# One layer of an SSM and sparse-attention trunk on eight cores: the input b repeated in memory and each half loaded by one transfer of 128 partitions

**Profiler page.** How to read it: one execution, slowest core, us unless ns; L and a number is a source line. 1 busy time by engine, 2 the same in 40 slices (tenths; PEclk the granted TensorE clock), 3 DMA queues, 4 the chain that set the end, 5 groups by cost and what they waited for, 6 DMA issues and landing times.

```text
span 688.8 us, 8305 instructions; the slowest of 8 cores (683.8 to 688.8 us)
## 1 busy us (share of the span) xinstructions
PE 464.9 (68%) x3610; PEld 241.6 (35%) x3610; DVE 182.3 (26%) x276; ACT 108.3 (16%) x189; POOL 138.9 (20%) x142
## 2 busy tenths in 40 slices
PE   3997856669748888866656665665666766655665
PEld 2897855559735556221212211121221200000000
DVE  3973790599995440100000000000000000000000
ACT  4832370323401431200000000000000000000001
POOL 5881760796671110000000000000000000000000
PEclk9999958697987996875565555555555555555555
DMA  8976935979529999999999999999999999999995
GB/s 239 324 161 104 319 97 98 338 262 322 215 67 331 335 336 351 342 327 333 344 345 344 338 334 342 350 343 340 331 344 349 338 347 322 347 344 345 343 325 196
DMA packets 35588, 205.10 MB, mean 298 GB/s; under 512 B 3865, under 2 KB 10329, under 8 KB 11872
## 3 DMA queue, kind: packets, MB, share of 16 engines
q1 hardware_dynamic: 34640, 203.38, 89.8%
q10 hardware_dynamic: 688, 0.62, 0.5%
q0 software_dynamic: 224, 0.57, 0.3%
HBM read 203.58 MB, written 0.98 MB: 297 GB/s over the span
## 4 chain that ended last, share of the span: by engine, by line
DMA 57%; PE 10%; ACT 1%; DVE 1%; issue 1%; POOL 0%; SPq 0%; DVEq 0%; ACTq 0%
DMA ring<-stream 57%; PE ps L1159 10%; DVE kk L855 1%; PE ps L1162 0%; POOL w_lo L456 0%; ACT L828 0%; ACT vtok L624 0%; ACT w_hi L624 0%; ACT ptc L624 0%; SPq L369 0%; ACT pr L714 0%; DVE lg L855 0%; ACT junk L825 0%; DVE nmax L1021 0%; ACT pt L624 0%
## 5 line engine op out<-in xcount | busy, mean ns | idle before, releaser
L1159 PE MATMUL ps<-ring,h_t 128*32 128x256 f32 x1408 | 158.0, 598 | 96.6 <-DMA ring<-stream 95.5
L1159 PEld LDWEIGHTS ps<-ring,h_t 128*32 128x32 f32 x1408 | 51.4, 152 | 196.9 <-DMA ring<-stream 138.9
L1159 PE MATMUL ps<-ring,ff_t 128*32 128x512 f32 (+1 forms) x360 | 81.9, 1005 | 50.9 <-DMA ring<-stream 50.9
L1159 PE MATMUL ps<-h_parts,w_hi 128*128 128x256 f32 x512 | 75.9, 306 | 22.2 <-ACT w_hi L624 17.6
L1159 PEld LDWEIGHTS ps<-h_parts,w_hi 128*128 128x128 f32 x512 | 71.1, 212 | 24.5 <-issue 17.9
L855 DVE TENSOR_TENSOR ff<-ps,sg 128x128 f32<-128x128 f32 x11 | 3.2, 291 | 256.4 <-ACT sg L844 256.4
L855 DVE TENSOR_TENSOR w_lo<-ring,w_hi 128x1024 fp32r<-128x1024 f32 x31 | 46.4, 1505 | 45.5 <-ACT w_hi L624 45.3
L1159 PEld LDWEIGHTS ps<-ring,ff_t 128*32 128x32 f32 x360 | 9.4, 138 | 123.3 <-DMA ring<-stream 93.3
L624 ACT ACTIVATE w_hi<-ring 128x1024 fp32r<-128x1024 f32 x40 | 41.3, 1050 | 65.3 <-DMA ring<-stream 43.4
L844 ACT ACTIVATE sg<-ps 128x128 f32<-128x128 f32 x11 | 3.1, 277 | 252.5 <-PE ps L1159 252.5
L1159 PE MATMUL ps<-h_parts,w_lo 128*128 128x256 f32 x256 | 38.6, 297 | 0.2 <-DVE w_lo L855 0.2
(11 more groups left out here) (211 smaller groups left out, 406.6 us busy)
## 6 DMA issues: line engine op xcount, KB each, us to landing
ring<-stream SPq DMA_DIRECT2D x183, 1024.0 KB, 32.7
ring<-stream SPq DMA_DIRECT2D x6, 512.0 KB, 12.8
xt<-xt SPq DMA_DIRECT2D x4, 512.0 KB, 11.2
b_half<-b SPq DMA_DIRECT2D x2, 1024.0 KB
f_half<-f_turn SPq DMA_DIRECT2D x16, 128.0 KB, 8.4
bias_copies<-bias_sb ACTq DMA_DIRECT2D x1, 576.0 KB, 8.2
c_sb<-c SPq DMA_DIRECT2D x1, 512.0 KB, 14.0
bt<-bias_copies SPq DMA_DIRECT2D x4, 128.0 KB, 13.1
```

Source lines behind the costliest of these rows:

```text
L1159: return nc.tensor.matmul(o, a, b, start=start, stop=stop)
```

**Starting point.**

| what | value |
|---|---|
| three runs, device time | 689.6, 692.2, 693.26 us; median 692.2 us |
| the profiled execution: span of its slowest core (core 7) | 688.8 us |
| spans of the eight cores in it | 683.8 to 688.8 us |
| busy, share of the span | PE 68%, DVE 26%, ACT 16%, POOL 20% |
| bytes moved by that core's transfers | 205.10 MB, 298 GB/s on average |

**Reference program.**

```python
h = rms_norm(x, attn_norm)
u, q, kc, vc, ks, vs, kw, vw, gates = split(h @ w_in)
# s5_glu: 64 groups of 16 channels, 64 complex states each
bb_re = f_re * b_re - f_im * b_im          # f from a_re, a_im, log_dt
bb_im = f_re * b_im + f_im * b_re
bu = einsum('blgh,gph->blgp', u, bb)       # inputs of the states
x_states = associative_scan(a_bar, bu)     # along the tokens
y_ssm = GLU(gelu(Re(C x_states) + d * u))
y_nsa = sparse_attention(q, kc, vc, ks, vs, kw, vw, gates)
x = x + concat(y_ssm, y_nsa) @ w_out
x = x + swiglu(rms_norm(x, ffn_norm))      # 2048 -> 5632 -> 2048
out = rms_norm(x, final_norm)
```

**Change tried.** The host code repeats the 32 rows of each half four times, so that the input b has 2 x 128 rows of 2048 float32 (2 MB instead of 0.5 MB). `load_b` then reads 128 different rows with one plain transfer, where before its source was a pattern that reads the same 32 rows four times over (a step of 0, four times).

```diff
             def load_b(half):
-                of = bass.AP(b_in.tensor, half * 2 * H * HALF * 2 * NS,
-                             [[0, STEP], [HALF * 2 * NS, 2 * H], [1, HALF * 2 * NS]])
-                sp.dma_start(b_half[:].rearrange("p r i s -> p (r i s)"), of).then_inc(b_half_in, 16)
+
+                sp.dma_start(b_half[:].rearrange("p r i s -> p (r i s)"), b_in[half]).then_inc(b_half_in, 16)
...
     b = np.stack([a["ssm_b_re"][0], a["ssm_b_im"][0]])
-    b = b.reshape(2, 2, HALF, 2, NS, H).transpose(1, 3, 5, 2, 0, 4)
+    b = b.reshape(2, 2, HALF, 2, NS, H).transpose(1, 3, 5, 2, 0, 4).reshape(2, 1, 2 * H, HALF * 2 * NS)
+    b = np.broadcast_to(b, (2, STEP, 2 * H, HALF * 2 * NS)).reshape(2, P, HALF * 2 * NS)
```

**Effect.** The edit saved 3.5% of the run time.

The changed kernel takes 666.7 us (median of 4 runs, 665.25 to 669.5), the kernel before 691.9 beside it: a ratio of 0.9645, interval [0.9613, 0.9678], 25 us faster. The forecast was 661.5. The profiled execution's span is 664.9 us, 23.9 under that of before.

What follows compares the result with a forecast made beforehand. The weight stream bounds the last 480 us, starting with `y_t`; the waits ahead of `y_t` were to shrink by 28.2 + 2.5 = 30.7 us, from 692.2 to 661.5 us, own range 655 to 668, 8 in 10 range 652 to 673.

Steps and rivals of the forecast that it cites:

- four queues: Old load of b: outer count of 4 deals it to four of 16 queues for some 16 us, delaying everything issued behind.
- the 24 under which the prediction would have called itself wrong: Sign at `y_t`, the scan's output: moving by less than 24 us means a new wait in DVE's row, 110 to 178.
- Steps 1 to 3: PE and DVE up to states 3: u 7 ends at 69.9, `up` starts 9.6 us earlier, states 3 end 9.7 earlier.
- step 2: DVE's `up`: with kc 0 long there, starts at about 70.5, 9.6 us earlier; `up` and `du` end at 84.9.
- Step 4: vc 0's tile lands near 90, ahead of PE at 104.2; the 12.98 us wait goes, vc 0 ends at 110.0.
- Step 5: DVE's keep of vc 0 comes at 110.2, 28.2 us earlier, and this shift goes through to `y_t`.
- Step 6: POOL's third product starts at 86 or so, 37 us earlier; POOL's chain has room, no cost enters the sum.
- Step 7: DVE's powers no longer run beside POOL's last product: 2.5 us gained, bounds 0 and 6.
- nothing: Rival: load of b still on four queues, or different rows read more slowly; stays near 692 us; chance 0.03.
- More: Rival: POOL's products set DVE's stretch to `y_t`, so POOL's shift of 37 to 39 us goes through: 654; chance 0.10.
- Less: Rival: only PE's two stops and the slow restarts behind them go, 20.9 us: 671; chance 0.14.
- Slower: Rival: POOL and DVE take turns, POOL's 38 us of products delaying DVE's path, costing 10 us: 702; chance 0.03.

Runs made afterwards that it cites:

- e10: Changed kernel with each half's eight loads of f made one 128-row transfer of rows of b, f's values left out: 661.8 us, 0.9561 of the kernel before.
- e11: e5 with f's second half repeated sixteen times in memory by one transfer, then loaded as 128 plain rows: 664.2 us, 0.9595 of the kernel before.
- e1: Changed kernel's repeated rows with a row of padding behind each copy, so the outer count stays 4: 692.6 us, 1.0002 of the kernel before.
- e2: Kernel before, rows not repeated in memory, each half of b loaded by four plain transfers of 32 partitions: 669.4 us, 0.9667 of the kernel before.
- e5: Changed kernel with f stored so that each reading is one 8 KB run, not sixteen of 512 B: 669.2 us, 0.9638 of the kernel before.
- e9: e5 with each load of f filling every eighth partition instead of 16 neighbouring ones: 670.9 us, 0.9641 of the kernel before.
- e8: e5 with each load of f reading 16 different rows of b, f's values left out: 673.0 us, 0.9674 of the kernel before.
- e6: Kernel before, its old loads of b kept, with f stored in 8 KB runs: 702.8 us, 1.0120 of the kernel before.

**Why the prediction was right or wrong.**

The direction, the cause and the place where the gain becomes time were right: four queues, everything issued behind b held back, and the end following `y_t`. Of 30.7 us forecast, 24.2 came at `y_t`. That is 0.2 us over the 24 under which the prediction would have called itself wrong and sent the reader to DVE's row; what is new there, the low part at 112.11 and powers as long as before, comes from POOL's late product.

- **Steps 1 to 3 (PE up to states 3): the times right within 0.6 us from `up` on, in part by luck.** `up` starts at 71.06 (forecast 70.5), states 0 at 84.60 (84.0), and vc 0 follows states 3 at 104.54 (104.2). But PE had ended u 7 at 68.9 (69.9), and step 2 had kc 0's tile "long there": it came at 66.0, behind the slow f, and its two low parts still stood ahead of `up`. The two misses cancel.
- **Step 4 (vc 0's tile): its landing missed, its end held.** It lands at 101.0 and not near 90, behind the slow f, but still ahead of PE, and vc 0 ends at 110.5 (110.0).
- **Step 5 (the keep at 110.2, 28.2 us earlier): 24.5.** The step let the keep follow PE's end of vc 0 and left out what stands ahead of it on DVE: the low part of vc 1, whose high part stands on ACT behind the block of POOL's third product. It came at 113.94, 3.7 late.
- **Step 6 (does POOL keep up?): this is the step that failed.** "The third product starts at 86 or so", and "POOL's chain has room". I priced the eight loads of f at their issue, 0.5 us each, and gave "their data" next to nothing. POOL gets f 10 to 11 us behind the end of the last issue, at 130 to 154 GB/s with the engines busy throughout. So the first products ended at 82.6 and not by 79; the second b landed 5.7 us behind its issue and not 3.1; and the third product started at 99.04. POOL had no room; it was the bound. The rows for this were there: before, too, POOL's two waits were ended by f.
- **Step 7 (powers free of POOL's product, 2.5): nothing, by the same miss.** The powers take 13.2 us as before, since the product is still beside them. The mechanism fits and was sized too small: in e10 and e11, where the product is over in time, the powers take 9.7, and keep to `y_t` is 4.4 less than before.

The sum closes: 30.7 less 3.7 at the keep, less 2.5 and 0.3 behind it, is 24.2. The span shows 23.9 of it, and the medians 25.3, because before's profiled execution lies 3.1 us under its median and that of after 1.8. Both misses went the same way, to the end of the bounds that the prediction had set (step 7 down to 0, step 5 within 4), which is why 666.7 still lies inside 655 to 668; that one slow f was behind both was not foreseen. Had f come in time and nothing else moved, states 2 at 100.94 with the distances of e11 (9.6 and 65.8) would have given `y_t` at 176.3, against my 178; this is an estimate.

Of the rivals, "nothing" fell with e1 and e2. "More" missed in its time, 654, but had the mechanism: POOL's shift goes through, 24.5 us at the third product and 24.2 at `y_t`; only the shift was not 37, because of f. Its limit shows in e11, where the product is 32.1 us earlier than before and `y_t` 29.6, as PE takes over. "Less" is nearer in time (671, 4.3 us off) than the forecast (5.2), but not by its mechanism: only 0.3 us of the shift is given back behind the keep, where `y_t` follows at 70.5 and before at 70.2. "Slower" had its mechanism: in e5, e9 and e11 POOL's first products come 2 to 3 us earlier than in the changed kernel, and states 0 start 2.5 to 3.7 us later, with `up` at 76.99 in e11 against 71.06. The changed kernel has it on its own cores: on 0, 2 and 6 the first product starts 9 us before DVE's first powers (`pow_in`) are through, and states 0 at 86.3 to 89.0; on the five others, where it starts at most 2.7 us before their end, at 82.0 to 85.3. That POOL's products delay DVE's work ahead of `up` fits this, and was not tried alone; it is far from the 28 us that the rival needed.

**What to carry to other kernels.**

Look at the outermost count of every transfer's pattern: a broadcast of four copies written as the leading step kept about four of the sixteen engines busy (0.26 and 0.29), cost 25 us through what stood behind it, and four plain loads of the same rows mend it as well as copies in memory do. When a slow transfer is removed, price the next one on the same path by its landing, not by its issue; here eight small loads took the place of the big one as the bound. And before saying that an engine has room, follow what stands behind its result on every engine, in that engine's order: POOL's product held DVE's keep through ACT, by two instructions that have nothing to do with the keep.

**What the runs showed of the hardware.**

- A load of 1 MB in eight transfers into 16 neighbouring partitions each moved at 130 to 154 GB/s with all DMA engines busy, whether its runs were 512 B (the changed kernel) or 8 KB (e5), and reading sixteen rows and not one left the first of them at 131 (e8). Spread over every eighth partition, a load landed in 3.0 us and not 5.2 (e9); why the engines are busy at the low rate is settled only in part by this.
- SP being held up at its issues, 19.67 us, could not be turned into time: freed of it in e6, with the load of b as before, the kernel was 1.2% slower.
- The powers, 13.2 us beside a POOL product of 128x512 and 9.7 without it, are the same instructions.
